# Norms with a token a partition, and first tiles made together by contraction tile

### What is the reference?

```
def rmsnorm(x, g):
    xf = x.astype(jnp.float32)
    y = xf * lax.rsqrt(jnp.mean(xf * xf, axis=-1, keepdims=True) + EPS)
    return (y * g.astype(jnp.float32)).astype(x.dtype)

def layernorm(x, g, b):
    ...
    y = (xf - mu) * lax.rsqrt(var + EPS)
...
def second_block(...):
        h = rms_norm(x, pre_mix_norm[l])
        proj = h @ w_in[l]
...
        x = x + rms_norm(mixed @ w_out[l], post_mix_norm[l])
        h = rms_norm(x, pre_ffn_norm[l])
        u = causal_dwconv(h @ ffn_w_up[l], ffn_conv_w[l], ffn_conv_b[l])
        gate, val = jnp.split(u, 2, axis=-1)
        f = (jax.nn.gelu(gate, approximate=True) * val) @ ffn_w_down[l]
        x = x + rms_norm(f, post_ffn_norm[l])
```

### What does the change do?

- The mean's product is turned round: a block of 128 tokens of the squares is the stationary operand and one column of 1/1024 the moving one, so that the means stand with a token a partition, a block a column. The sum of the first seven squares and the eighth square go in as two groups of products, so that the last addition is dropped.
- The root and the reciprocal work on these 4 or 6 columns. `spread` puts the reciprocals back on all partitions: each column, repeated, is the stationary operand and the identity the moving one; VectorE then reads them from PSUM. The layer norm's second mean is made in the same way.
- ScalarE takes a root of a parameter ahead of the mean, and casts the next weight piece before the norm's root.
- Behind mix0 and ffn0 the first two output tiles are made together, contraction tile by contraction tile (`products`); behind ffn1, pre_mix and pre_ffn the first three. `product_tokens` goes by contraction tile too.

```
 def product_tokens(...):
             for g in range(count):
                 hi, lo = weight(name, first_idx + g)
-                for b, dst in zip(blocks, dsts):
-                    cols = slice(b * BLK, (b + 1) * BLK)
-                    for k in range(kt):
-                        a_hi, a_lo, made = acts[g * kt + k]
-                        pe.wait_ge(*made[0].at(made[1]))
+                for k in range(kt):
+                    a_hi, a_lo, made = acts[g * kt + k]
+                    pe.wait_ge(*made[0].at(made[1]))
+                    for b, dst in zip(blocks, dsts):
+                        cols = slice(b * BLK, (b + 1) * BLK)
                         ins = three(dst, a_hi[:, cols], a_lo[:, cols], hi[:, k, :], lo[:, k, :],
...
+        def spread(key, blocks, *freed_by):
+            ps = claim(("rstd", key), 2, *freed_by)
+            pe.wait_ge(*inv_made.at(key))
+            for b in range(blocks):
+                ins = T.matmul(ps[:, b * P:(b + 1) * P], inv[:, b:b + 1].broadcast_to([P, P]), ident,
+                               start=True, stop=True)
+            ins.then_inc(*rstd_full.up(key))
+
         def mean(norm):
-            ps = claim(("mean", norm), 2, (rms_made, norm))
-            pe.wait_ge(*sq_added.at((norm, KD - 1)))
-            for t0, n in SEGS[norm]:
-                ins = T.matmul(ps[:, t0:t0 + n], mean_ones, sq_sum[:, t0:t0 + n], start=True, stop=True)
+            blocks = WIDTH[norm] // P
+            ps = claim(("mean", norm), 1, (rms_made, norm))
+            pe.wait_ge(*sq_added.at((norm, KD - 2)))
+            for b in range(blocks):
+                T.matmul(ps[:, b:b + 1], sq_sum[:, b * P:(b + 1) * P], mean_ones[:, 0:1], start=b == 0, stop=False,
+                         skip_group_check=True)
+            pe.wait_ge(*squared.at((norm, KD - 1)))
+            for b in range(blocks):
+                ins = T.matmul(ps[:, b:b + 1], SQ[norm][1][:, b * P:(b + 1) * P], mean_ones[:, 0:1], start=False,
+                               stop=True, skip_group_check=True)
             ins.then_inc(*mean_full.up(norm))
+            spread(norm, blocks, (normed, (norm, KD - 1, len(SEGS[norm]) - 1)))
+
+        def products(group, acts, segs):
+            got = [(name, idx, dst, *weight(name, idx)) for name, idx, dst in group]
+            for k, (a_hi, a_lo, made) in enumerate(acts):
+                pe.wait_ge(*made[0].at(made[1]))
+                for name, idx, dst, hi, lo in got:
+                    for t0, n in segs:
+                        ins = three(dst[:, t0:t0 + n], hi[:, k, :], lo[:, k, :], a_hi[:, t0:t0 + n],
+                                    a_lo[:, t0:t0 + n], k == 0, k == len(acts) - 1)
+                    if k == len(acts) - 1:
+                        ins.then_inc(*piece_done.up((name, idx)))
...
 def ffn(...):
-                        ps = claim((f.tag, "up", tile), 2, (conv3_made, (f.tag, tile)))
-                        product(f.up, f.base * 44 + tile, acts, f.segs, ps)
+                        first = 2 if f.width == TALL else 3
+                        if done == side == 0:
+                            group = [(f.up, f.base * 44 + i, claim((f.tag, "up", i), 2, (conv3_made, (f.tag, i))))
+                                     for i in (0, FFT, 1)[:first]]
+                            products(group, acts, f.segs)
+                        elif 2 * done + side >= first:
+                            ps = claim((f.tag, "up", tile), 2, (conv3_made, (f.tag, tile)))
+                            product(f.up, f.base * 44 + tile, acts, f.segs, ps)
...
-        ps = claim("ln_square", 2, (ln_rms, 0))
+        ps = claim("ln_square", 1, (ln_rms, 0))
         for t in range(4):
             pe.wait_ge(*ln_squared.at(t))
-            for t0, n, shift in conv_cols:
-                ins = T.matmul(ps[:, t0:t0 + n], mean_ones, upad[:, t, t0 + shift:t0 + shift + n],
-                               start=t == 0, stop=t == 3)
+            for b in range(TALL // P):
+                at_b = b * P + (2 * PAD if b * P >= TX else 0)
+                ins = T.matmul(ps[:, b:b + 1], upad[:, t, at_b:at_b + P], mean_ones[:, 0:1],
+                               start=t == b == 0, stop=t == 3, skip_group_check=True)
         ins.then_inc(*ln_mean.up(1))
+        spread("ln", TALL // P, (ln_scaled, 3))
...
-        for m in range(8):
+        products([("sbqk", m, claim(("sbqk", m), 1, (sbqk_made, m))) for m in range(3)], h2, SEG_X)
+        for m in range(3, 8):
...
-        def rms(norm):
-            n, width = NORMS.index(norm), WIDTH[norm]
+        def rms(norm, name, idx):
+            blocks = WIDTH[norm] // P
+            S.activation(warm, param("eps"), ACT.Sqrt)
+            split_to(name, idx)
             act.wait_ge(*mean_full.at(norm))
...
-            S.activation(rstd[:, 0:width], bank(("mean", norm), 2)[:, 0:width], ACT.Sqrt,
+            S.activation(root[:, 0:blocks], bank(("mean", norm))[:, 0:blocks], ACT.Sqrt,
                          bias=param("eps")).then_inc(*rms_made.up(norm))
...
         def reciprocal(norm):
-            add_square(norm, KD - 1)
-            width = WIDTH[norm]
+            blocks = WIDTH[norm] // P
             dve.wait_ge(*rms_made.at(norm))
-            V.reciprocal(rstd[:, 0:width], rstd[:, 0:width]).then_inc(*rstd_made.up(norm))
+            V.reciprocal(inv[:, 0:blocks], root[:, 0:blocks]).then_inc(*inv_made.up(norm))
+            dve.wait_ge(*rstd_full.at(norm))
+            return bank(("rstd", norm), 2)
```

More of the change, by code:

```diff
@@ L179, in build @@
     mod_row = sbuf("mod_row", 512)
+    root = sbuf("root", 6)
+    inv = sbuf("inv", 6)
+    warm = sbuf("warm", 1)
     cond = sbuf("cond", 2 * KD)
@@ L452, in build @@
     squared, sq_added, mean_full, rms_made = signal("squared"), signal("sq_added"), signal("mean_full"), signal("rms_made")
-    rstd_made, gain_made, normed = signal("rstd_made"), signal("gain_made"), signal("normed")
+    inv_made, rstd_full = signal("inv_made"), signal("rstd_full")
+    gain_made, normed = signal("gain_made"), signal("normed")
     h_hi_made, h_lo_made = signal("h_hi_made"), signal("h_lo_made")
@@ L458, in build @@
     ya_mul, ya_hi_made, ya_lo_made = signal("ya_mul"), signal("ya_hi_made"), signal("ya_lo_made")
-    ln_mean, centered, ln_squared, ln_rms, ln_rstd = (
-        signal(n) for n in ("ln_mean", "centered", "ln_squared", "ln_rms", "ln_rstd"))
+    ln_mean, centered, ln_squared, ln_rms = (
+        signal(n) for n in ("ln_mean", "centered", "ln_squared", "ln_rms"))
     ln_scaled, yb_made, yb_hi_made, yb_lo_made = (
@@ L660, in pe_program @@
         for t in range(4):
[L661 to L664, removed]
+            ps_v = claim(("v", t), 2, (u_made, t))
+            ps_gate = claim(("gate", t), 2, (gate_made, t))
+            if t == 0:
+                products([("in_ab", 12, ps_v), ("in_ab", 16, ps_gate)], h, SEG_BOTH)
+            else:
+                product("in_ab", 12 + t, h, SEG_BOTH, ps_v)
+                product("in_ab", 16 + t, h, SEG_BOTH, ps_gate)
             steps(mod_work)
@@ L1039, in square, with modulated @@
             S.activation(to[:, 0:width], src, ACT.Square).then_inc(*squared.up((norm, k)))
-        def rms(norm):
-            n, width = NORMS.index(norm), WIDTH[norm]
+        def rms(norm, name, idx):
+            blocks = WIDTH[norm] // P
+            S.activation(warm, param("eps"), ACT.Sqrt)
+            split_to(name, idx)
             act.wait_ge(*mean_full.at(norm))
[L1044 to L1047, removed]
-            S.activation(rstd[:, 0:width], bank(("mean", norm), 2)[:, 0:width], ACT.Sqrt,
+            S.activation(root[:, 0:blocks], bank(("mean", norm))[:, 0:blocks], ACT.Sqrt,
                          bias=param("eps")).then_inc(*rms_made.up(norm))
-        def modulated(norm, layer, part, h_over):
-            rms(norm)
+        def modulated(norm, layer, part, h_over, name, idx):
+            rms(norm, name, idx)
             mod = mods[layer]
@@ L1060, in modulated, with plain @@
                                  bias=mod[:, part * 8 + k, who:who + 1]).then_inc(*h_hi_made.up((norm, k, who)))
-        def plain(norm, h_over):
-            rms(norm)
+        def plain(norm, h_over, name, idx):
+            rms(norm, name, idx)
             act.wait_ge(*piece_done.at(h_over))
@@ L1126, in act_program @@
         steps(mod_work)
-        rms("mix0")
+        rms("mix0", "in_ab", 12)
         act.wait_ge(*mod_added.at((0, 1)))
@@ L1164, in act_program @@
         act.wait_ge(*ln_mean.at(1))
-        act.wait_ge(*normed.at(("mix0", KD - 1, 1)))
-        S.activation(rstd, bank("ln_square", 2)[:, 0:TALL], ACT.Sqrt, scale=2.0,
+        S.activation(root, bank("ln_square")[:, 0:6], ACT.Sqrt, scale=2.0,
                      bias=param("eps")).then_inc(*ln_rms.up(0))
@@ L1178, in act_program @@
         mod_work = adaln(1)
-        modulated("ffn0", 0, 3, ("out_ab", 7))
+        modulated("ffn0", 0, 3, ("out_ab", 7), "up", 0)
```

(31 more changed lines are left out.)

### Where does the old version spend its time?

One profiled execution on the slowest core, in us unless ns is written; L12 is line 12 of the kernel. 1 busy time (PEld: TensorE's weight loads), 2 busy tenths in 40 slices (PEclk: granted clock), 3 DMA queues, 4 the chain that ended last, 5 costly groups with the idle time before them and its releaser, 6 DMA issues.

```text
span 3299.8 us, 32117 instructions
## 1 busy us (share of the span) xinstructions
PE 2926.0 (89%) x13140; PEld 2275.4 (69%) x13140; DVE 1351.7 (41%) x2067; ACT 1132.1 (34%) x1726; POOL 1052.0 (32%) x447
## 2 busy tenths in 40 slices
PE   5887789999999788988999979997788999879996
PEld 3776568888888665446888857776655478668885
DVE  5898243313313444663423342523444521252324
ACT  4122423313313324443423334542234332343422
POOL 3334424434334223002444432230111134324442
PEclk7988789999999897889999989987778899989998
DMA  5222312213222212001232222122110023312231
GB/s 189 77 71 83 109 45 96 91 64 102 83 77 79 66 58 69 28 1 64 89 102 96 85 94 71 54 72 66 33 35 26 20 67 97 118 64 97 95 97 63
DMA packets 72274, 246.67 MB, mean 75 GB/s; under 512 B 8128, under 2 KB 8768, under 8 KB 72128
## 3 DMA queue, kind: packets, MB, share of 16 engines
q1 hardware_dynamic: 64944, 228.78, 21.1%
q10 hardware_dynamic: 7184, 15.84, 1.4%
HBM read 240.40 MB, written 4.19 MB: 74 GB/s over the span
## 4 chain that ended last, share of the span: by engine, by line
PE 72%; DVE 17%; ACT 6%; issue 2%; DMA 2%; POOL 1%; ACTq 0%; DVEq 0%
PE psum L527 20%; PE psum L529 20%; PE psum L528 20%; DVE conv L1714 5%; PE psum L629 3%; PE psum L618 2%; ACT scores L1227 1%; DVE small L1815 1%; DVE scratch L1640 1%; PE psum L575 1%; DVE rstd L1585 1%; PE psum L963 1%; PE psum L576 1%; DVE scratch L1609 1%; DVE h_lo L1602 1%
## 5 line engine op out<-in xcount | busy, mean ns | idle before, releaser
L2187 POOL TENSOR_TENSOR w_lo<-w_raw,w_hi 128x1024 fp32r<-128x1024 f32 (+2 forms) x443 | 1051.7, 2380 | 2213.3 <-ACT w_hi L1008 2210.9
L527 PE MATMUL psum<-h_hi,w_hi 128*128 128x512 f32 (+1 forms) x2272 | 860.0, 379 | 60.5 <-DVE h_lo L1602 31.8
L529 PE MATMUL psum<-h_hi,w_lo 128*128 128x512 f32 (+1 forms) x2272 | 844.5, 372 | 0.0
L528 PE MATMUL psum<-h_lo,w_hi 128*128 128x512 f32 (+1 forms) x2272 | 842.7, 371 | 0.0
L1008 ACT CAST w_hi<-w_raw 128x1024 fp32r<-128x1024 f32 (+2 forms) x451 | 456.7, 1016 | 418.6 <-PE psum L529 332.7
L527 PEld LDWEIGHTS psum<-h_hi,w_hi 128*128 128x128 f32 x2272 | 436.6, 192 | 159.2 <-issue 57.2
L1640 DVE SCALAR_TENSOR_TENSOR scratch<-psum,params,scratch 128x511 f32<-128x511 f32 (+3 forms) x400 | 268.2, 689 | 590.9 <-ACT scratch L1071 585.1
L529 PEld LDWEIGHTS psum<-h_hi,w_lo 128*128 128x128 f32 x2272 | 436.2, 192 | 78.6
L528 PEld LDWEIGHTS psum<-h_lo,w_hi 128*128 128x128 f32 x2272 | 437.2, 192 | 76.5 <-issue 2.2
L1071 ACT ACTIVATE scratch<-psum,params 128x512 f32<-128x512 f32 (+1 forms) x148 | 116.8, 790 | 437.5 <-PE psum L529 437.5
L527 PE MATMUL psum<-g_hi,w_hi 128*128 128x512 f32 (+1 forms) x704 | 257.9, 366 | 2.9 <-DVE g_lo L1678 2.9
(11 more groups left out here) (329 smaller groups left out, 3408.9 us busy)
## 6 DMA issues: line engine op xcount, KB each, us to landing
w_raw<-in_up SPq DMA_DIRECT2D x132, 512.0 KB, 3.4
w_raw<-in_mod SPq DMA_DIRECT2D x96, 512.0 KB, 3.4
w_raw<-in_down SPq DMA_DIRECT2D x48, 512.0 KB, 3.4
w_raw<-in_gate SPq DMA_DIRECT2D x24, 512.0 KB, 3.4
w_raw<-in_in_ab SPq DMA_DIRECT2D x20, 512.0 KB, 3.4
w_raw<-in_down_end SPq DMA_DIRECT2D x24, 384.0 KB, 3.0
w_raw<-in_xbc SPq DMA_DIRECT2D x16, 512.0 KB, 3.4
w_raw<-in_qk SPq DMA_DIRECT2D x10, 512.0 KB, 3.4
```

The source lines that it names most:

```text
L527: T.matmul(to, s_hi, m_hi, start=first, stop=False)
L528: T.matmul(to, s_hi, m_lo, start=False, stop=False)
L529: return T.matmul(to, s_lo, m_hi, start=False, stop=last)
L2187: G.tensor_tensor(w_lo[i % NHALF][:, 0:kt * cols], raw[i % NRAW][:, 0:kt * cols], f32(w_hi[i % NHALF][:, 0:kt * cols]), ALU.subtract).then ...
```

### How fast was the old version?

| engine or group (page) | busy us | of the span or mean of one |
|---|---|---|
| TensorE matmul (PE) | 2926.0 | 89% |
| VectorE (DVE) | 1351.7 | 41% |
| ScalarE (ACT) | 1132.1 | 34% |
| GpSimd (POOL) | 1052.0 | 32% |
| L2187, low half of a weight, POOL | 1051.7 | 2380 ns |
| L1008, high half of a weight, ACT | 456.7 | 1016 ns |
| L1714, long convolution, DVE | 187.8 | 1565 ns |

### Faster or slower?

Run time went up by 0.51%.

The changed kernel took 3319.07 us, the median of 7 runs (3310.16 to 3324.79), against 3301.78 us of the kernel before (median of 7, 3296.24 to 3307.42): slower by a ratio of 1.0051, 95% interval 1.0036 to 1.0066. The profiled execution took 3319.07 us, its span is 3317.6 us.

The account below looks back on a forecast made before the run. The prediction took the norms as bound by a serial chain over the engines with nothing overlapping. Norms 20, joint tiles and v product 17, groups of three -6 made 31 us faster: 3271 us, range 3253 to 3286.

Parts of the forecast that it names:

- The norms, "20 us together": Shorter serial chain at all nine norms: 2 us saved at each of six, 2.6 at three, 20 us together.
- Root and reciprocal: In the norms' chain, both shrink to six columns or fewer, perhaps 0.3 us each.
- the mean of 4 or 6 products "behind the last square": In each norm, only 4 or 6 small products of the mean follow the last square, two instructions each.
- The forecast price of 0.22 us an instruction: Small f32 products of mean and spread: 0.22 us an instruction, from 32 that took 7.03 us.
- The layer norm, "gains nothing": Layer norm: 16 instructions in 7.53 us become 48, about 10.6 us, which pays for its shorter reciprocal.
- The pair behind the second norm, "about 6 us": Two output tiles made together fill TensorE's waits for h_lo behind the second norm: about 6 us gained.
- The pair behind the first norm, "about 6 us": Two output tiles made together fill TensorE's waits for h_lo behind the first norm: about 6 us gained.
- The v product of the third norm, "5 us": Behind the third norm, the v product no longer waits for four tiles: 5 us gained.
- The groups of three, "-2 us three times": Behind three norms, weight slots coming free together delay the next tile some 3 us: -2 us each, counted three times.
- the gain of 1 us: Groups of three first tiles gain about 1 us, since with 512 tokens one tile nearly fills TensorE already.
- The strongest rival that the prediction named: Small products at 0.4 us, layer norm 9 us worse, group stalls 6 each, first norm's gain lost: 3312 us; slower 0.03.

### Why was the prediction wrong?

The forecast was 31 us faster, 3271 us; the kernel got 17 us slower, 3319 us. Of the miss of 48 us, 17 are a term that the sum didn't have; the other 31 are terms that were mis-sized.

**The main cause: where three small tiles were put.** The new tiles root, inv and warm moved all activations by 128 bytes in SBUF while the weights stayed. With that the matmuls of 512 columns start 233 ns apart in place of 229, at the same granted clock of 1.00; some 7,400 of them stand back to back in the trace. With the same tiles at the end of SBUF and the rest of the change left as it is, the kernel took 3301.19 us, level with the kernel before (ratio 0.9999, interval 0.9988 to 1.0010); three unused tiles in the kernel before, and nothing else, made it take 3317.18 us against 3300.87. So the places cost 16 to 18 us and are the whole of the measured slowdown. The step that failed: the prediction read the diff for instructions and waits alone and put the change of all other matmuls at nothing, without a reason.

**The change itself was forecast 31 us faster and is worth nothing.** The points below compare the profile of the kernel before with that of the changed kernel with its three tiles at the end of SBUF, so that all others lie as before; where a number is of the changed kernel as it was, that is said.

- *The norms, "20 us together": mis-sized.* From the last product ahead of a norm to the first behind it the profiles give 3.4 us less at the second norm, ffn0 (15.4 to 12.0), 1.1 at the fourth, ffn1, 1.1 over final and pre_mix, 2.1 over post_mix and pre_ffn, and 0.8 from the last product to the end: some 8.5 us where about 15 were counted. Root (0.26 us) and reciprocal (0.18) came out as forecast. The step that failed is the mean of 4 or 6 products "behind the last square": the products with the sum of the first seven squares were taken as hidden, but in the changed kernel at ffn1 that sum is ready only 0.06 us before the eighth square is. Both groups run one after the other, 16 or 24 instructions, in place of one add of 0.69 us and the old product. The forecast price of 0.22 us an instruction was fair only at TensorE's lower clock: a group of 8 took 1.02 us (0.13 each) in a stretch with a granted clock of 1.00 and 1.84 (0.23) at 0.50. What a norm gains depends on that too: at ffn1 the changed kernel as it was had 1.00 during its mean, and the gap was 2.8 us shorter than before (8.2 against 11.0), while with the tiles at the end of SBUF the clock fell to 0.50 within the mean, and it was 1.1.
- *The layer norm, "gains nothing": worse.* Its 48 small instructions took 10.3 us, as forecast (10.6), where the 16 large ones took 7.5, and the spread took 2.9 more. From the start of these products to VectorE's first use of the reciprocals it is 13.5 us before and 18.2 after, 4.8 more (16.9, and 3.4 more, in the changed kernel as it was).
- *The pair behind the second norm, "about 6 us": right in size, but mostly for another reason.* Its two tiles took 18.3 us in place of 26.7, and a wait of 2.5 us for the low half of a weight follows: 5.8 us net. The holes that the pair was to fill, waits of 0.41 to 0.47 us at six contraction tiles, made up 2.8 us before. The rest came with TensorE's clock, which the prediction didn't count: before, through the holes, 0.50 was granted until 489.5 us, and with the pair, without a hole, only until 471.6. The whole of the two tiles, before and with the pair (window, its length, then busy us and number of instructions by engine; the third number from the end is the granted clock):

```profile
474.20:500.80 26.60, 23.84 (x97) 17.34 (x98) 15.88 (x30) 9.52 (x15) 4.99 (x2) 0.71 0.12 40
```

```profile
468.40:486.80 18.40, 18.39 (x97) 16.13 (x98) 13.68 (x27) 7.79 (x14) 0.00 (x0) 0.91 0.00 1
```

- *The pair behind the first norm, "about 6 us": mostly lost.* With its norm it let the convolution begin 7.2 us earlier, but the convolution ended only 4.3 us earlier, and behind the layer norm 2.4 us were left when the stage's last product ended.
- *The v product of the third norm, "5 us": the wrong sign, and then the largest.* It was to begin with the first tile of h. It claims six PSUM banks, in which TensorE's products land, and only six were to be had; two of them hold the spread reciprocals until VectorE has read them for all of h. TensorE waited 15.2 us, against 9.4 before, and from the last product ahead of the norm to the first behind v it took 2.7 us longer than before. With v in three banks that wait is 3.4 us and the kernel took 3289.16 us, 12.0 less by the medians. The prediction read the order of the products and not the banks that they claim.
- *The groups of three, "-2 us three times": right in kind, too small.* Without them the kernel took 3290.43 us, 10.8 us less by the medians, so each costs about 3.6, give or take 2. Behind each group TensorE waits 2.6 to 2.9 us for the low half of a weight, as forecast, and the gain of 1 us that was set against it isn't there.

The strongest rival that the prediction named, small products of 0.4 us an instruction, didn't come about either: none of these groups took over 0.26 us an instruction. Its own terms, 9 and 15 us lost and 11 gained, come to about 3315 us and not to 3312.

Stage by stage the lead of the changed kernel with its tiles at the end of SBUF goes up and down: 2.4 us ahead of the second norm, 11.4 behind its pair and the wait, 5.5 ahead of the third norm, 7.2 ahead of ffn1, 6.0 behind pre_mix, 0.9 ahead of post_mix, 2.9 behind pre_ffn, and -0.2 at the end. Not all of it is explained: in the first feed-forward part behind its pair, with equal instructions, 5.9 us are lost again. The granted clock there is 0.96 against 0.98 before (window from 510 to 1090 us), and 0.97 in four other profiles. What lowers it in one execution and not in another stays open.

The two repairs, three banks for v and no groups of three, were tried one at a time and not together.

### What carries over to other kernels?

Put small new tiles where they move nothing, at the end of SBUF, and look at the number of matmuls per 100 us in a stretch that no one changed before explaining a result by the change. Before you count on a product that starts early, list every PSUM bank that it claims and who reads it last; a group that frees all weight slots at once stops the weights' pipeline. An early part of a sum is only worth splitting off if it is ready clearly earlier than the last part. When TensorE's waits are filled, look at its granted clock as well: it can be worth more than the waits.

### What did the runs show of the hardware?

The pitch of the weight products' matmuls (from the start of one to the start of the next), in which weights (stationary) and activations (moving) come from SBUF, depends on how the two lie to each other: with activations moved by 0, 64, 128 and 256 bytes against the weights it was 228.9, 232.4, 233.3 and 229.0 ns for 512 columns at a granted clock of 1.00, and moving weights and activations together by 128 bytes left it at 228.9 (second feed-forward part). At a granted clock of 0.50 no such difference shows: 426.3 ns before and 426.4 in the changed kernel, over some 300 matmuls each. With 256 columns the mean went from 116.2 to 114.9 ns with the 128 bytes, but it was 114.8 as well when weights and activations moved together, so that isn't shown to be the distance. The Trainium skill (SBUF — State Buffer, section Who interferes with whom) gives TensorE two independent read ports, one for the moving operand and one for weight loads. Two independent ports alone give no reason why the distance should matter; the runs show that it does, and they decide. Why it does isn't shown by any run here.

A product of one moving column is hardly cheaper than one of 128: in the changed kernel's third norm, at a granted clock near 0.50, 12 instructions of one column took 2.70 us and the 12 of the spread, with 128 columns, 2.90, which is 0.23 and 0.24 us an instruction. The Trainium skill (TensorEngine Tiling (Array Packing), section Instruction Overhead) says that a matmul of one column has the same latency as one of 60; no run here has 60 columns, and the trace agrees in kind.
